# Hybrid decoder step on 8 cores: the last feed-forward block by seven products, the last two down projections as one, and LayerNorm 1 by pairs

## The edit

Three things change. The up projection of block 7 is done by seven products too, as four more `U` steps; with that `hsave`, `hload`, `up7` and `hid7` go, and one set of X buffers is left (its sums wait for product M5 or M1 of the `U` step before). The down projections of blocks 6 and 7 become one step `dnL` per output channel and token tile of `TL`, with 16 matmuls in a group; all hidden channels of both blocks stay in memory (`hid5`, `hid6`, `hid_last`), and so must all eight down weights: three come through the ring, five go into the places of quadrants of h, each when the last product that reads this quadrant is done. The normalization of LayerNorm 2 stands among `dnL` steps. In LayerNorm 1, `drain(2)` stands for all steps.

```diff
 def weight_order():
-    for b in range(1, 7):
-        order += [("U", b, p) for p in (1, 2, 3)]
-        if b < 6:
-            order.append(("U", b + 1, 0))
-        order += [("D", b, i) for i in range(4)]
-    return order + [("up7", 7, p) for p in range(4)] + [("dn7", 7, i) for i in range(4)]
+    for b in range(1, 6):
+        order += [("U", b, p) for p in (1, 2, 3)] + [("U", b + 1, 0)] + [("D", b, i) for i in range(4)]
+    order += [("U", 6, p) for p in (1, 2, 3)] + [("U", 7, p) for p in range(4)]
+    return order + [("DL", b, i) for i in range(4) for b in (6, 7)]
...
         else:
-            drain(2 if todo and todo[0][0] == "hT" else 1)
-    steps.append(("hsave", 0))
+            drain(2)
...
-    steps += [("wp", N_RING + 3), ("wp", N_RING + 7)]
+    steps += [("wp", N_RING + i) for i in range(3, 8)]
...
     for t in range(4):
-        for i in range(8):
-            steps.append(("up7", i // 2 + 4 * (i % 2), t))
+        for i in range(16):
+            steps.append(("dnL", i, t))
+            if t >= 2:
+                tail.append(("peS", t, i))
             if t > 0 and i == 0:
-                sums_left(0)
+                sums_left(1 if t >= 2 else 0)
             if t > 0 and i == (2 if t == 3 else 1):
                 norm_start(t - 1)
                 norm_step(4, 0)
-            elif i == 2 and t == 1:
-                norm_step(4, 0)
-            elif i > 3:
-                norm_step(0, 2 if t == 1 else 1)
-        for i in range(16):
-            steps.append(("dn7", i, t))
-            if t >= 2:
-                tail.append(("peS", t, i))
+            else:
+                norm_step(1, 2 if i > 3 else 1)
             sums_left(2 if t >= 2 else 0)
-            norm_step(1, 1)
...
-                    pool.wait_ge(*w_done(N_RING - 5 if s < N_RING + 7 else N_RING - 1))
+                    pool.wait_ge("bk", "Ux", 7, 3, ("M2", "M4", "M1", "M5", "M3")[s - N_RING - 3])
...
-    def x_before(s):
+    def x_before(s, product):
         k = U_STEPS.index(s)
-        return U_STEPS[k - 2] if k >= 2 else None
+        if k == 0:
+            return None
+        return ("bk", "Ux") + WORDER[U_STEPS[k - 1]][1:] + (product,)
...
+            elif kind == "dnL":
+                i, t = key
+                ...
+                for k in range(16):
+                    blk, p, f2 = 6 + k // 8, k // 2 % 4, k % 2
+                    s = WSTEP[("DL", blk, dc % 8 // 2)]
+                    pe.wait_ge(w_buf(s)[1], "w", s)
+                    for q in ("C11", "C12", "C21", "C22"):
+                        pe.wait_ge("hid", blk, p, q)
...
+                    mm = pe.h.matmul(ps(b, n), w[:, (1, 0, 3, 2)[2 * h2 + f2], u, p, :],
+                                     hid_row(4 * blk + p, f2)[:, n0:n0 + n], start=(k == 0), stop=(k == 15))
```

More of the change, by code:

```diff
@@ L319, in back_banks @@
             i += 1
-        elif s[0] in ("out", "up7", "dn7"):
+        elif s[0] in ("out", "dnL"):
             bank[s] = (j % 6, 1)
@@ L1195, in _build, with hid_row @@
     SQ1 = [(t, dc) for t, dc in XRL if dc > 0]
-    SQ2 = [s[1:] for s in BACK if s[0] == "dn7" and s[1] > 0]
+    SQ2 = [s[1:] for s in BACK if s[0] == "dnL" and s[1] > 0]
     RL0 = [s[1:] for s in BACK if s[0] == "up0"]
-    RL7 = [s[1:] for s in BACK if s[0] == "up7"]
+    def hid_row(n, f2):
+        if n == 31:
+            return hid_last[f2]
+        return hid[n % 5 if n < 29 else n - 24][:, f2, :]
     def w_buf(s):
-        if s < N_RING + 4:
+        if s < N_RING + 3:
             return raw[s % 4], "raw%d" % (s % 4)
-        return last_w[s - N_RING - 4], "last_w%d" % (s - N_RING - 4)
+        return last_w[s - N_RING - 3], "last_w%d" % (s - N_RING - 3)
     def w_done(s):
@@ L1441, in pe_back @@
                 hold(b, 1, ("acc",) + step)
-            elif kind == "up7":
-                fc, t = key
-                s, f2 = N_RING + fc % 4, fc // 4
+            elif kind == "dnL":
+                i, t = key
+                dc = DCL[i]
+                u, h2 = dc % 2, dc // 8
                 b, nb = BB[step]
                 take(b, nb)
-                pe.wait_ge(w_buf(s)[1], "w", s)
-                for i in range(2):
-                    pe.wait_ge("hload%d" % i, 0)
-                w = w_buf(s)[0].rearrange("p q (c n) -> p q c n", c=8)
@@ L1460, in pe_back @@
-                hold(b, nb, ("rl7",) + key)
-            elif kind == "dn7":
-                i, t = key
-                dc = DC7[i]
-                s, u, h2 = N_RING + 4 + dc % 8 // 2, dc % 2, dc // 8
-                b, nb = BB[step]
-                take(b, nb)
-                pe.wait_ge(w_buf(s)[1], "w", s)
-                pe.wait_ge("hid7", 7, t)
-                w = w_buf(s)[0].rearrange("p q (u c n) -> p q u c n", u=2, c=4)
-                n0, n = TL[t]
-                narrow(ps(b, n), [(w[:, (1, 0, 3, 2)[2 * h2 + fc // 4], u, fc % 4, :], hid7[fc // 4][:, fc % 4, n0:n0 + n])
-                                  for fc in range(8)]).then_inc(*M.up("bk", *step))
+                for k in range(16):
[4 more added lines that the diff above has]
+                        pe.wait_ge("hid", blk, p, q)
+                    w = w_buf(s)[0].rearrange("p q (u c n) -> p q u c n", u=2, c=4)
+                    mm = pe.h.matmul(ps(b, n), w[:, (1, 0, 3, 2)[2 * h2 + f2], u, p, :],
+                                     hid_row(4 * blk + p, f2)[:, n0:n0 + n], start=(k == 0), stop=(k == 15))
@@ L1478, in pe_back @@
                     take(6, 1)
-                pe.wait_ge("acc", "dn7", i, t)
-                mm = pe.h.matmul(ps(6, n), ones2, acc[:, DC7[i], t0:t0 + n], start=(i == 0), stop=(i == 15))
+                pe.wait_ge("acc", "dnL", i, t)
+                mm = pe.h.matmul(ps(6, n), ones2, acc[:, DCL[i], t0:t0 + n], start=(i == 0), stop=(i == 15))
                 if i == 15:
@@ L1561, in act_back @@
                 act.wait_ge("rl", *key)
-                if n >= 5:
+                if 5 <= n < 29:
                     act.wait_ge(*w_done(WSTEP[("D", (n - 5) // 4, 3)]))
+                if n >= 30:
+                    act.wait_ge("convT", "last")
                 t0 = HALF * (q[2] == "2")
-                act.h.activation(out=hid[n % 5][:, int(q[1] == "2"), t0:t0 + HALF], in_=g, func=AF.Square) \
+                act.h.activation(out=hid_row(n, int(q[1] == "2"))[:, t0:t0 + HALF], in_=g, func=AF.Square) \
                     .then_inc(*M.up("hid", *key))
-            elif kind == "up7":
-                fc, t = key
-                t0, n = TL[t]
-                g = tmp[2 + RL7.index(key) % 2][:, :n]
-                act.wait_ge("bk", *step)
-                act.h.activation(out=g, in_=out_of(step), func=AF.Relu).then_inc(*M.up("rl7", *key))
-                act.wait_ge("rl7", *key)
-                act.h.activation(out=hid7[fc // 4][:, fc % 4, t0:t0 + n], in_=g, func=AF.Square).then_inc(*M.up("hid7", *key))
-            elif kind == "dn7":
+            elif kind == "dnL":
                 i, t = key
                 t0, n = TL[t]
-                a, Q = acc[:, DC7[i], t0:t0 + n], ln2[t % 2][1]
+                a, Q = acc[:, DCL[i], t0:t0 + n], ln2[t % 2][1]
                 act.wait_ge("acc", *step)
@@ L1645, in dve_back @@
                     dve.wait_ge("mean", "stat" + last, t)
-                    dve.wait_ge(*(("acc", "dn7", 15, t) if last else ("acc", "out", t, 15)))
+                    dve.wait_ge(*(("acc", "dnL", 15, t) if last else ("acc", "out", t, 15)))
                 else:
```

76 lines of the change are left out of this document (23 added, 53 removed).

## The computation

```python
p = x @ w_in                              # q, k, v, a, g
z = concat(attention(q, k, v), conv_module(a, g)) @ w_out
h = layer_norm(DN_ALPHA * x + z, ln1_g, ln1_b)
f = square(relu(h @ w_up)) @ w_down       # w_up 2048 x 8192, w_down 8192 x 2048
y = layer_norm(DN_ALPHA * h + f, ln2_g, ln2_b)
```

## The kernel as it stood

| | us |
|---|---|
| median of 3 runs | 1590.39 (1588.73 to 1591.02) |
| the profiled execution | 1587.09 |
| its span, core 7 | 1586.0 |
| spans of the other cores | 1574.5 to 1581.8 |
| TensorE busy (matmuls) | 1510.7 (95% of the span) |
| VectorE busy | 942.9 (59%) |
| ScalarE busy | 521.8 (33%) |
| GpSimd busy | 337.6 (21%) |

### Its profile

The page is one execution under the profiler, slowest core; times in us unless marked ns, Lnnn a source line. Parts: engine busy times, 40 slices in busy tenths (PEclk is TensorE's granted clock), DMA queues, the critical chain, the costliest instruction groups (busy, mean ns, idle before and its releaser), DMA issues.

```text
span 1586.0 us, 32441 instructions; the slowest of 8 cores (1574.5 to 1586.0 us)
## 1 busy us (share of the span) xinstructions
PE 1510.7 (95%) x12280; PEld 1138.3 (72%) x12280; DVE 942.9 (59%) x1336; ACT 521.8 (33%) x1066; POOL 337.6 (21%) x310
## 2 busy tenths in 40 slices
PE   4999999999989899889999999999999999999986
PEld 3766557887657687678678687786786877765775
DVE  0599999999556436663545454454454444442774
ACT  0001222433867512383024042050240420402566
POOL 3000000000021134312042051240420512301342
PEclk9999999999989999999999999999999999999998
DMA  9995984566499761625444744646447444592122
GB/s 138 141 165 95 160 143 98 120 108 123 62 157 174 146 139 47 136 61 123 91 74 88 132 81 71 141 83 123 91 81 133 81 80 81 110 182 57 54 83 81
DMA packets 85623, 171.75 MB, mean 108 GB/s; under 512 B 25520, under 2 KB 66384, under 8 KB 76256
## 3 DMA queue, kind: packets, MB, share of 16 engines
q0 software_dynamic: 43152, 114.53, 45.3%
q1 hardware_dynamic: 42320, 55.15, 13.6%
HBM read 260.80 MB, written 40.19 MB: 190 GB/s over the span
## 4 chain that ended last, share of the span: by engine, by line
PE 82%; DMA 7%; DVE 4%; issue 3%; ACT 2%; POOL 1%; DVEq 0%; ACTq 0%; POOLq 0%; SPq 0%
PE psum L1437 25%; PE psum L705 24%; PE psum L1357 13%; PE psum L1356 12%; PE psum L1364 5%; DMA slots<-winP 3%; DMA vc<-cvP 3%; DVE acc L1650 2%; DMA xr<-xTP 1%; DMA v<-vscr 1%; DVE acc L1623 1%; ACT acc L1594 1%; PE psum L804 1%; DVE acc L1743 1%; PE psum L1480 1%
## 5 line engine op out<-in xcount | busy, mean ns | idle before, releaser
L1437 PE MATMUL psum<-hid,raw 128*128 128x344 bf16 x2688 | 393.3, 309 | 1.6 <-ACT hid L1565 1.6
L1437 PEld LDWEIGHTS psum<-hid,raw 128*128 128x128 bf16 x2688 | 262.9, 98 | 130.3 <-issue 1.9
L1047 DVE SCALAR_TENSOR_TENSOR cacc<-u_ext,pch_s,cacc 128x1062 f32<-128x1062 bf16 x210 | 264.5, 1318 | 1.1
L1736 DVE TENSOR_TENSOR acc<-psum,acc 128x344 f32<-128x344 f32 x240 | 124.0, 517 | 152.7 <-PE psum L1437 152.7
L705 PE MATMUL psum<-xo_s,slots 128*128 128x344 bf16 (+2 forms) x1344 | 200.2, 311 | 1.3 <-DMA slots<-winP 1.3
L705 PEld LDWEIGHTS psum<-xo_s,slots 128*128 128x128 bf16 x1344 | 131.4, 98 | 69.9 <-issue 2.0
L1554 ACT COPY tmp<-psum 128x516 f32<-128x516 f32 x72 | 42.1, 585 | 369.8 <-PE psum L1357 369.8
L1266 POOL TENSOR_TENSOR ln_Q<-ln_Q,tmp 128x172 f32<-128x172 f32 (+5 forms) x105 | 97.5, 932 | 173.5 <-ACT tmp L1588 89.5
L1304 POOL TENSOR_TENSOR raw<-raw 128x2048 bf16<-128x2048 bf16 x24 | 97.7, 4070 | 134.6 <-DVE X L1680 134.6
L551 POOL DMA_DIRECT2D slots<-winP x36 | 19.2, 541 | 370.0 <-PE psum L705 331.6
L1560 ACT ACTIVATE tmp<-tmp 128x516 f32<-128x516 f32 x96 | 60.6, 631 | 93.5 <-DVE tmp L1706 60.5
(11 more groups left out here) (202 smaller groups left out, 2734.3 us busy)
## 6 DMA issues: line engine op xcount, KB each, us to landing
raw<-wupP POOLq DMA_DIRECT2D x32, 1024.0 KB, 8.8
raw<-wdnP POOLq DMA_DIRECT2D x28, 1024.0 KB, 7.9
slots<-winP POOLq DMA_DIRECT2D x36, 512.0 KB, 10.9
wo<-woutP POOLq DMA_DIRECT2D x16, 512.0 KB, 19.9
ks<-ck SPq DMA_DIRECT2D x8, 1020.0 KB, 10.9
vs<-cv SPq DMA_DIRECT2D x8, 1020.0 KB, 14.8
koutT<-kst SPq DMA_DIRECT2D x24, 172.0 KB, 5.3
xr<-xTP SPq DMA_DIRECT2D x16, 258.0 KB, 7.7
```

The source lines that it names most:

```text
L1047: dve.h.scalar_tensor_tensor(out=o, in0=i_, scalar=pch[:, ch, j:j + 1], in1=o, op0=ALU.mult, op1=ALU.add).then_inc(*M.up("tap", ch, j))
L1437: mm = pe.h.matmul(ps(b, n), w[:, (1, 0, 3, 2)[2 * h2 + f2], j % 2, p, :], hid[(4 * blk + p) % 5][:, f2, t0:t0 + n], start=(k == 0), stop= ...
L1736: dve.h.tensor_tensor(out=a, in0=p, in1=a, op=ALU.add).then_inc(*M.up("acc", *step))
```

## A guess before measuring

It took TensorE, with 82% of the chain of waits, as the bound: 1587.1 us less 11.3 at the end and 9.5 in LayerNorm 1 gives 1566.3, plus 3.3 to the median, 1569.6 us; own range 1562 to 1577.

## On the chip

Faster: a run takes 1.1% less time than it did.

| | before | after |
|---|---|---|
| median of the runs, us | 1590.39 | 1572.89 |
| ratio, 95% interval | | 0.9886 [0.9868, 0.9905] |
| profiled execution, us | 1587.09 | 1572.89 |
| span, slowest core | 1586.0 (core 7) | 1571.8 (core 5) |
| TensorE busy, us | 1510.7 | 1502.9 |

By the ratio the change is 18.1 us faster (1.14%; the two medians differ by 17.5); 20.8 us were forecast, 1569.6 us. Some executions of each kernel ran with one die at a lower granted clock; ratios and times here leave them out (of kernel 4, traced in such an execution, the four cores of the other die are kept).

What follows compares the result with a forecast made beforehand.

Steps and rivals of the forecast that it cites:

- U(7,0..3): Block 7's up projection: four seven-product steps of 12.3 us, 49.3 us together, single X buffers costed at nothing.
- hid: First dnL group: wait for the last hid tile, 0.3 us left after fourteen matmuls hide 2.3 us.
- dnL and statistics: Merged down projections of blocks 6 and 7: 113.2 us over four token tiles, plus 3.0 us of statistics products.
- The new waits: TensorE waiting on VectorE's additions beside LayerNorm 2: 4.8 us in tile 2, 3.1 in tile 3, none in tile 1.
- the rival without new waits: End stretch: ScalarE and VectorE run ahead, so the 9.4 us of waits go; 1560 us, chance 0.11.
- The clock: Granted clock drops once behind the 3.8 us wait in tile 2, costing 1.5 us.
- The weights: Last eight down weights: the six late loads land at T0 + 8.4 to 39.9, 4.7 us slack at the last, no cost.
- LayerNorm 1: Output projection with LayerNorm 1: two-step draining fills VectorE's wait for xr; gain 9.5 us, bounds 0 and 12.
- the end: From U(6,3) to the last matmul group: 184.6 us against 195.9, gain 11.3 us, between 3 and 21.
- weights together: Last weights: six loads all end at T0 + 39.9, fifth group waits 16.6 us; 1586 us, chance 0.06.
- slow weights: Last weights: loads keep order but are slow; gain eaten from 11.4 us spacing, 1593 us at 12; chance 0.04.

Runs made afterwards that it cites:

- kernel 4: After with only the column sums on TensorE up to four groups behind their dnL instead of two; ratio to before 0.9869.
- kernel 3: After with one LayerNorm 2 normalizing operation behind each dnL instead of four at once, and column sums up to four groups behind; ratio to before 0.9827.
- kernel 11: kernel 9 with LayerNorm 1's normalizing operations one behind each tile's step instead of two behind the pair; 1557.5 us, ratio to before 0.9806.
- kernel 9: kernel 3 with the up projection's third weight load issued behind out step 12 of tile 2 instead of step 5; ratio to before 0.9813.
- kernel 8: After with the last five weight loads held until the first dnL group of tile 0 is done; 1579.0 and 1579.2 us.
- kernel 7: After with each dnL split into two groups of 8, plus one normalizing operation behind each dnL and column sums lagging up to four groups; ratio to before 0.9915.
- the second trace: After run and traced once more, unchanged; 1569.7, 1571.1 and 1571.7 us, ratio to before 0.9890.

## Afterwards

### Why the prediction was right

*U(7,0..3)*: 49.3 us forecast, 49.28 measured; no wait for X or X1, one set of buffers cost nothing.

*hid*: 0.3 forecast, 0.49 measured.

*dnL and statistics*: tiles 0 and 1 were 42.8 + 37.7 us with some of the 3.0 us; measured 43.1 and 38.7 us. A matmul at 112 columns took 49 ns (sixteen from 1549.98 to 1550.77). The Trainium skill ("TensorE: Matmul & The Clock Gate", Back-to-back issue gap) would have had it at some 81 ns for 128; the trace disagrees, in a stream with weight loads too.

*The new waits*: 3.8 in tile 2 was 3.3; the slower pace behind it, 1.0, was about 1.0; 1.0 and 2.1 us in tile 3 were 0.92 and 1.82. Kernel 3 shows their cause. "The order of VectorE is fixed", said against the rival without new waits, is true only of the order as written: kernel 3 ends at 1561 us, where that rival stood (1560).

*The clock*: I placed the drop behind tile 2's wait. On core 5 the 3.3 us wait brought none, and the drop followed the 1.82 us wait in tile 3:

```profile
1515.00:1520.00 5.00, 2.77 (x28) 2.56 (x29) 4.90 (x6) 1.84 (x4) 1.68 (x2) 1.00 0.10 35
...
1545.00:1550.00 5.00, 4.04 (x39) 4.00 (x40) 4.86 (x10) 3.75 (x11) 1.87 (x4) 0.66 0.24 76
```

(Windows of after, columns as in the earlier trace rows.) Its size is right: 0.34 of 5 us is 1.7 us, 1.5 forecast; cores 3 and 6 had none, and their matmuls ended 182.6 us behind `U(6,3)` instead of 184.2.

*The weights*: no wait for `last_w`, as forecast. But the first of the six was issued 1.74 us into `U(7,3)`, not at its start: it stands behind GpSimd's subtraction (L1295, to 1412.7). It landed 12.4 us after that start instead of 8.4, the last 41.5 instead of 39.9. The group that needs the last starts at about 1455.6 (1423.22 + 0.49, and 12 groups of 2.66), 44.7 us in: 3.2 us of slack instead of 4.7, and 1.3 us more since only its ninth matmul reads that weight. I had named the queue and not the instruction ahead in it.

*LayerNorm 1*, the step that was mis-sized: 9.5 forecast, 5.9 and 7.0 by the ratios. The sign came true on the slowest cores only (statistics of tile 1 against the output projection's start: 126.25 us on core 7 before, 118.6 on core 5 after; on median cores 123.6 and 119.6). Three things were wrong. The waits of one core, the worst of eight, were taken for the kernel's. I left 1.8 us of TensorE's 11.3 us of waits; 6.1 remained on core 5. And the sentence "The early pairs put VectorE some 5 us behind (two more operations than before), which six banks, three steps of two groups, take up." failed: the pairs left a wait of 2.9 us behind the second of them (before, the longest such wait was 1.8 on core 7, 2.3 on any core). With single operations (kernel 11) it is 1.6.

The clock in LayerNorm 1 fell in both kernels. Over 640 to 700 the granted clock averaged 0.97 or 0.98 on all eight cores of before, and 0.97 on seven and 0.94 on one of after. I had read that it stayed at 1.00 there; that holds for the window of the earlier trace rows, with waits of up to 1.8 us, but behind the 3.1 us wait ahead of the statistics core 7 of before shows:

```profile
676.00:682.00 6.00, 4.88 (x28) 3.73 (x29) 3.59 (x9) 4.67 (x10) 3.26 (x5) 0.72 0.18 62
```

In kernel 9 five cores keep 1.00 over 640 to 700, in kernel 11 seven: part of their gain is clock.

In sum the end gained 11.6 us on the profiled cores (11.3 forecast) and LayerNorm 1 6 to 7 (9.5), and that is the 18.1 us measured. Of the rivals, weights together fell by kernel 8, and with it slow weights: the first three loads stood 6.9 us apart even when issued in one go, far from 11.4.

### What to carry to other kernels

When products that fed on ScalarE give way to sums that VectorE must add, look at every block of operations on VectorE that used to be harmless: spreading them one by one behind the groups took 7.7 us off the end here (some 5 by the times). Merging two accumulations saves no matmul, but halves the additions and doubles the time that the banks cover; here it carried 10.4 of the end's 11.6 us, and which of the two did it is open. And size a step on all cores, not on the slowest one: where a wait differs from core to core, the slowest core's wait is an upper bound of what its removal gives.

### What the runs showed of the hardware

The same waits did not bring the same clock. In after every core waits 3.3 us at the same column sum of tile 2. Windows of core 0 and of core 3, 1508 to 1518:

```profile
1508.00:1518.00 10.00, 9.64 (x74) 9.13 (x75) 8.03 (x11) 7.05 (x16) 5.86 (x6) 0.69 0.34 121
```

```profile
1508.00:1518.00 10.00, 6.92 (x71) 6.20 (x72) 9.90 (x11) 4.84 (x10) 4.59 (x4) 1.00 0.20 71
```

On cores 0, 2 and 4 the clock fell in tile 2, on 1, 5 and 7 in tile 3, on 3 and 6 not at all; in the second trace the cores were others. So a drop behind one such wait is a chance, to be priced as one: the end stretch was 0.7 to 1.8 us longer on the six cores with a drop than on the other two (184.4). And kernel 7, with 18 waits of up to 0.95 us, kept 1.00 through its end stretch (core 0):

```profile
1370.00:1556.00 186.00, 175.99 (x1519) 134.49 (x1518) 126.57 (x221) 83.88 (x165) 81.11 (x72) 1.00 0.41 92
```

The Trainium skill ("TensorE: Matmul & The Clock Gate", A second HAM failure mode: psum-queue depth-cycling) tells of a kernel whose frequent short idling between groups lowered the clock; these 18 waits had no drop behind them. The shortest wait of an end stretch with a drop behind it was 1.82 us, and none of kernel 8's sixteen waits for weights (0.4 to 3.0 us, on eight cores) had one.
